# A transformer stack on one core: residual stream and output sums kept by rows

### What does this kernel compute?

```python
def rms_norm(x, w):
    y = x * lax.rsqrt(jnp.mean(x * x, axis=-1, keepdims=True) + RMS_EPS)
    return y * w
...
# layers 0 and 1 (shift, scale, gate come from c @ mod_w + mod_b)
h = rms_norm(x, norm_w[layer, s, 0]) * (1.0 + scale) + shift
y = mixer(h)            # s = 0
y = (silu(h @ w_gate) * (h @ w_up)) @ w_down     # s = 1
x = x + gate * rms_norm(y, norm_w[layer, s, 1])
...
# layers 2 and 3: the same without shift, scale and gate
h = h + rmsnorm(mixer(rmsnorm(h, pre)), post)
```

### Which lines change?

The stream `X` is held by rows: two halves of 128 rows, 1024 columns each. In the feed-forward part and the output projection the activations are now the stationary operand and the weights move, 512 columns wide. Row sums of squares come from ScalarE's own accumulation, and the ones-matrix sums go. The normalised rows are transposed on TensorE to make `HH` and `HL`, and the products of the gated part are transposed in the same way (`tr`). The last two tiles of each output sum are used first for one half of the rows and then for the other, so that the first half's residual and next normalisation (`ends`, `begins`) are issued before the second half's. The gate rows come into `GB` by rows, with a ones-matrix product per gate block, and the side tiles are loaded in halves.

```diff
-    def ffn(sub, f):
-        for j in range(FC):
-            k = take_tile("GU")
-            emit("gu", sub, f, j, k)
-            background()
-            emit("silu", f, j, k)
-            if j:
-                emit("parted", f, j - 1)
...
-        for m in range(KC):
-            for half in range(2):
-                k = take_tile("DN")
-                emit("dn", f, m, half, k)
-            emit("ydn", sub, f, m, k)
...
+    def lines_of(n):
+
+        m = n - STAG
+        return [(t, (0, 1)) for t in range(m)] + [(t, (q,)) for q in range(2) for t in range(m, n)]
+
+    def sums(sub, n, ks=None, between=None):
...
+            emit("acc", sub, t, n, tile[t], qts, ks)
...
+            if t == n - 1 and qts == (0,):
+                ends(sub, 0)
+
+    def ends(sub, qt):
+        emit("rms", 2 * sub + 1, qt)
+        emit("residual", sub, qt)
+        if sub < 7:
+            emit("rms", 2 * sub + 2, qt)
+            emit("xn", sub + 1, qt)
+        else:
+            emit("store", qt)
+
+    def begins(sub, qt):
+        emit("xt", sub, qt)
+        emit("ht", sub, qt)
...
+    def ffn(sub, f):
+        begins(sub, 0)
+        ks = []
+        for j in range(NG):
+            if j == 0:
+                ks = [take_tile("GU", 1), take_tile("GU", 0)]
+                for half in range(2):
+                    emit("gu", sub, f, j, half, ks[half], (0,))
+                ends(sub - 1, 1)
+                begins(sub, 1)
+                for half in range(2):
+                    emit("gu", sub, f, j, half, ks[half], (1,))
+                background()
+            else:
+                k = take_tile("GU")
+                emit("gu", sub, f, j, 0, k, (0, 1))
+                emit("tr", f, j - 1)
+                emit("parted", f, j - 1)
+                background()
+                k = take_tile("GU")
+                emit("gu", sub, f, j, 1, k, (0, 1))
+                background()
+            emit("silu", f, j, st["use"] - 1)
...
     def mixer_cd(sub):
+        begins(sub, 0)
+        ends(sub - 1, 1)
+        begins(sub, 1)
         drain(proj_T("cd", 0, CD_PRE, True, (0, 1, 2, 3)), proj_M("cd", 0, 1, (2, 3)))
...
+                elif step == "acc":   # TensorE, output sums
...
+                                i = mm3(banks[b][:, :], hi[:, kc, t], lo[:, kc, t], h[:, c], l[:, c], first, last)
...
+            def rms(n, qt):           # ScalarE
...
+                    lane.sq = up(e.activation(SQ[:, :], src, ACT.Square, accum_out=stat(n, qt, half)), s_sq,
+                                 (n, qt, half))
```

More of the change, by code:

```diff
@@ L100, in mods, with o_tiles @@
     def mods(layer, sub, a, b):
-        return [(("mod", layer, sub), "T", chunks(256 * i, 2), False) for i in range(a, b)]
+        return [(("mod", layer, sub), "MD", i, False) for i in range(a, b)]
+    def o_tiles(name, n):
+        for m in range(n // 2):
+            out.append((name, "O", m, True))
     def ffn(gate, up, down, off):
-        for j in range(FC):
-            out.append(((gate, up), "GU", (j, off), True))
-        for m in range(KC):
+        for j in range(NG):
             for half in range(2):
-                out.append((down, "DN", (m, half), True))
+                out.append(((gate, up), "GU", (j, half, off), True))
+        o_tiles(down, FC)
     out += mods(0, 0, 0, 8)
@@ L173, in wait_ge, with up @@
             self.e.wait_ge(sem, n)
-    def up(self, ins, sem, key=None):
+    def up(self, ins, sem, *keys):
         ins.then_inc(sem, 1)
         n = self.n[sem.name] = self.n.get(sem.name, 0) + 1
-        if key is not None:
-            self.table[sem.name, key] = n
+        for key in keys:
+            if key is not None:
+                self.table[sem.name, key] = n
         return sem, n
@@ L196, with block_of, is_gate, spread @@
 NSPLIT = len(SPLIT)
+ACC_TILE = [0, 2, 3, 5, 6, 7]
 FIRST_SIDE = 6
+STAG = 2
+def block_of(n):
+    return ACC_TILE[n] if n < FIRST_SIDE else 8 + n - FIRST_SIDE
+def is_gate(n):
+    return block_of(n) % 12 >= 8
 def schedule():
     o = []
-    st = {"use": 8, "split": 0, "acc": 0, "side": 0, "half": 0, "g": 0, "hold": False}
-    waiting = []
+    st = {"use": 8, "split": 0, "acc": 0, "side": 0, "half": 0, "g": 0, "hold": False, "sub": 0}
+    waiting, gates = [], []
     def emit(*step):
         o.append(step)
+    def spread():
+        while gates:
+            emit("gmul", gates.pop(0))
+    def over():
+        n = waiting.pop(0)
+        emit("over", n)
+        if is_gate(n):
+            gates.append(n)
     def mod_half(half):
+        spread()
         emit("modv", st["acc"], half)
@@ L223, in background @@
     def background():
-        if not st["hold"] and st["side"] < len(SIDE):
+        if not st["hold"] and st["side"] < len(SIDE) and 8 + st["side"] < 12 * st["sub"] + 24:
             side_half()
@@ L240, in take_tile @@
         k = SPLIT_NO[i]
-        while st["split"] <= min(k + 2, NSPLIT - 1):
+        while st["split"] <= min(k + ahead, NSPLIT - 1):
             emit("split", st["split"])
@@ L317, in pairs, with transposed @@
             yield
-    def transposed(mix, cs=range(KC), ring=(4, 5, 6, 1, 2, 3)):
+    def transposed(mix, cs=range(KC), ring=(4, 5, 6)):
         for n, c in enumerate(cs):
@@ new lines, in sums @@
+    def sums(sub, n, ks=None, between=None):
+        tile = {}
+        for t, qts in lines_of(n):
+            if t not in tile:
+                tile[t] = take_tile("O", 2 if t <= n - STAG else 2 - (t - n + STAG))
+            emit("acc", sub, t, n, tile[t], qts, ks)
+            if between:
+                between(t)
+            if t < n - STAG and t % 2 == 1:
+                background()
[9 more added lines that the diff above has]
+            emit("store", qt)
@@ new lines, in begins, with early, between @@
+    def begins(sub, qt):
+        emit("xt", sub, qt)
+        emit("ht", sub, qt)
+    def early(sub):
+        if sub < 3:
+            last = need(12 * sub + 19)
+            emit("modulate", sub + 1, last)
+        elif sub == 3:
+            need(12 * sub + 11)
+    def ffn(sub, f):
+        begins(sub, 0)
+        ks = []
+        for j in range(NG):
+            if j == 0:
[15 more added lines that the diff above has]
+                emit("gu", sub, f, j, 1, k, (0, 1))
+                background()
+            emit("silu", f, j, st["use"] - 1)
+        emit("tables",)
+        def between(t):
+            if t == 1:
+                emit("tr", f, NG - 1)
+                emit("parted", f, NG - 1)
+            if t == 6:
+                early(sub)
+        sums(sub, NG, None, between)
@@ L356, in mixer_ab @@
+    def out_proj(mix, sub, ks):
+        early(sub)
+        sums(sub, KC // 2, ks)
     def mixer_ab(sub):
+        for qt in range(2):
+            emit("ht", sub, qt)
         st["hold"] = True
@@ L492, in schedule @@
         if j == 4:
-            emit("xstats", 0)
+            for qt in range(2):
+                emit("rms", 0, qt)
+                emit("xn", 0, qt)
+                emit("xt", 0, qt)
             emit("lookup",)
@@ L520, with build @@
 ORDER = schedule()
-ACC_TILE = [0, 2, 3, 5, 6, 7]
-def build(nc, wall, xin, vecs, consts, onehot, sinks, table, gup, out, scratch):
+def build(nc, wall, xin, vecs, rows, consts, onehot, sinks, table, gup, out, scratch):
     ctx = ExitStack()
@@ L542, in build @@
         Y = sb("Y", [128, KC, S])
-        RS = sb("RS", [128, S])
-        LN = sb("LN", [128, S])
-        SQ = [sb(f"SQ{i}", [128, S]) for i in range(2)]
+        SQ = sb("SQ", [128, 512])
+        ST = sb("ST", [128, 128])
+        GB = [sb(f"GB{i}", [128, D]) for i in range(2)]
+        MBN = sb("MBN", [128, 2, 256])
         VEC = sb("VEC", [128, NV])
@@ L550, in build @@
         MOD = sb("MOD", [128, 24])
-        SIDER = [sb(f"SIDER{i}", [128, TW]) for i in range(MRING)]
+        SIDER = [sb(f"SIDER{i}", [128, TW // 2]) for i in range(MRING)]
         ACC = [[sb(f"ACC{i}{j}", [128, 256]) for j in range(2)] for i in range(2)]
-        G4 = sb("G4", [128, 8])
         COL = sb("COL", [128, 1])
@@ L603, in build @@
             SMH = sb("SMH", [128, 40], F, ph)
+            AT = [sb(f"AT{i}", [128, 384], F, ph) for i in range(2)]
             POOLS["hy", 0] = POOLS["hy", 1] = att_pool("hy", ph)
@@ L768, in project @@
                     for kc in range(KC):
-                        lane.wait_ge(*at(s_hl, (lane.sub, kc)))
+                        for qt in range(2):
+                            lane.wait_ge(*at(s_hl, (lane.sub, qt, kc // 4)))
                         for x in range(parts):
@@ L817, in tensor @@
                     free[7] = [(s_modu, a[0])]
[L818 to L824, removed]
+                elif step == "xt":
+                    sub, qt = a
+                    lane.wait_ge(s_con, 16)
+                    for half in range(2):
+                        b = x_bank(sub, qt, half)
+                        claim(b)
+                        lane.wait_ge(*at(s_xn, (sub, qt, half)))
```

(159 more changed lines are left out.)

397 lines of the change are left out of this document (148 added, 249 removed).

### What did one profiled run look like?

How to read it: one execution, slowest core, us unless ns; L and a number is a source line. 1 busy time by engine, 2 the same in 40 slices (tenths; PEclk the granted TensorE clock), 3 DMA queues, 4 the chain that set the end, 5 groups by cost and what they waited for, 6 DMA issues and landing times.

```text
span 1590.2 us, 25790 instructions
## 1 busy us (share of the span) xinstructions
PE 1459.1 (92%) x10884; PEld 1382.1 (87%) x10884; DVE 924.5 (58%) x1622; ACT 664.6 (42%) x1084; POOL 1.9 (0%) x8
## 2 busy tenths in 40 slices
PE   7789989999989888999999888899998888899997
PEld 6768778999978887999988788799997877799996
DVE  3677957776567565655455564655445555555543
ACT  1433344434344434444434354544434445544441
POOL 0000000000000000000000000000000000000000
PEclk9788888999989889999999899999999988999999
DMA  7736534675536442554453222344453332255441
GB/s 322 247 134 225 186 133 159 256 258 191 210 127 235 162 155 105 206 179 157 164 184 129 97 105 82 108 184 177 147 194 133 121 106 74 86 185 186 145 171 56
DMA packets 41055, 257.77 MB, mean 162 GB/s; under 512 B 4571, under 2 KB 6779, under 8 KB 16364
## 3 DMA queue, kind: packets, MB, share of 16 engines
q1 hardware_dynamic: 40080, 253.48, 44.3%
q10 hardware_dynamic: 764, 2.38, 0.4%
q0 software_dynamic: 96, 0.26, 0.1%
HBM read 254.76 MB, written 1.08 MB: 161 GB/s over the span
## 4 chain that ended last, share of the span: by engine, by line
PE 80%; DVE 11%; ACT 6%; issue 2%; DMA 1%; DVEq 0%; ACTq 0%
PE bank L727 22%; PE bank L728 21%; PE bank L729 21%; PE bank L740 14%; DVE wl L1378 2%; ACT wh L1180 2%; DVE ACC L1381 1%; DVE Y L1381 1%; PE bank L873 1%; DMA raw<-wall 1%; PE bank L896 1%; DVE SIDER L1378 1%; ACT SQ L1092 1%; DVE ab_s L1526 0%; PE bank L840 0%
## 5 line engine op out<-in xcount | busy, mean ns | idle before, releaser
L1378 DVE TENSOR_TENSOR wl<-raw,wh 128x2048 fp32r<-128x2048 f32 (+3 forms) x213 | 437.4, 2054 | 341.1 <-ACT wh L1180 340.8
L727 PE MATMUL bank<-HH,wh 128*128 128x256 f32 x2080 | 605.7, 291 | 25.1 <-DVE HL L1381 14.4
L728 PE MATMUL bank<-HL,wh 128*128 128x256 f32 x2080 | 597.6, 287 | 0.0
L729 PE MATMUL bank<-HH,wl 128*128 128x256 f32 x2080 | 597.2, 287 | 0.0
L727 PEld LDWEIGHTS bank<-HH,wh 128*128 128x128 f32 x2080 | 407.8, 196 | 29.6 <-issue 28.4
L728 PEld LDWEIGHTS bank<-HL,wh 128*128 128x128 f32 x2080 | 407.5, 196 | 1.2 <-issue 0.5
L729 PEld LDWEIGHTS bank<-HH,wl 128*128 128x128 f32 x2080 | 407.0, 196 | 0.3
L1180 ACT ACTIVATE wh<-raw 128x2048 fp32r<-128x2048 f32 (+3 forms) x213 | 364.7, 1713 | 70.9 <-PE bank L729 59.7
L727 PE MATMUL bank<-AH,wh 128*128 128x256 f32 x704 | 202.6, 288 | 0.0
L729 PE MATMUL bank<-AH,wl 128*128 128x256 f32 x704 | 198.1, 281 | 0.0
L728 PE MATMUL bank<-AL,wh 128*128 128x256 f32 x704 | 197.9, 281 | 0.0
(11 more groups left out here) (222 smaller groups left out, 1446.5 us busy)
## 6 DMA issues: line engine op xcount, KB each, us to landing
raw<-wall SPq DMA_DIRECT2D x150, 1024.0 KB, 4.8
raw<-wall SPq DMA_DIRECT2D x64, 704.0 KB, 4.1
SIDER<-wall SPq DMA_DIRECT2D x40, 1024.0 KB, 5.9
raw<-wall SPq DMA_DIRECT2D x6, 512.0 KB, 3.7
BIAS<-scratch SPq DMA_DIRECT2D x1, 2048.0 KB, 9.7
raw<-wall SPq DMA_DIRECT2D x2, 576.0 KB, 3.6
X<-xin ACTq DMA_DIRECT2D x1, 1024.0 KB, 9.9
out<-X SPq DMA_DIRECT2D x1, 1024.0 KB, 3.9
```

The source lines that it names most:

```text
L727: e.matmul(o, lh, rh, start=first, stop=False, skip_group_check=True)
L728: e.matmul(o, lh, rl, start=False, stop=False, skip_group_check=True)
L729: return e.matmul(o, ll, rh, start=False, stop=last, skip_group_check=True)
L1378: return e.tensor_tensor(o, x, y, op)
```

### How long did it take before?

| | |
|---|---|
| median of three runs | 1591.64 us (1588.37 to 1593.59) |
| profiled execution, its own time | 1591.97 us |
| its span | 1590.2 us |
| TensorE matmul busy | 1459.1 us (92%), 10884 instructions |
| TensorE weight load busy | 1382.1 us (87%), 10884 instructions |
| VectorE busy | 924.5 us (58%) |
| ScalarE busy | 664.6 us (42%) |
| mean granted clock of TensorE | 0.934 |
| chain that ended last | PE 80%, DVE 11%, ACT 6%, issue 2%, DMA 1% |

### What happened to the run time?

The edit cost 1.3% of the run time.

The changed kernel takes 1610.97 us (median of four runs, 1608.29 to 1614.11) where the kernel before takes 1590.83 us. The ratio is 1.0127, with a 95% interval of 1.0098 to 1.0156: slower by 1.3%. The prediction of 1550 us, 1512 to 1586, was wrong in its direction. The profiled execution took 1614.11 us, with a span of 1612.4 us.

A forecast was written before the change was run, and what follows sets the result against it. The prediction took TensorE to bound the kernel inside the feed-forward sums. Bodies gain about 56 us, three boundaries before mixers lose 21, the end saves 4: about 40 us off, to 1550 us, range 1512 to 1586.

The forecast's parts named there:

- the gain of matmuls 512 columns wide: Feed-forward sums and output projections: 7,104 matmuls of 256 columns become 3,552 of 512, saving 46 to 92 us, taken as 60.
- The sums: Feed-forward and output sums, the bodies between boundaries: wider matmuls and removed statistics, less added transposes, gain about 56 us.
- the statistics: Within the output sums: half of 128 ones-matrix sums go, at an estimated 0.43 us of TensorE each, saving 24 us.
- new transposes: Feed-forward parts: 176 added transposes of products cost 37 us at the chain's rate, taken as 28 since some may run faster.
- the 46 us that the forecast took for its lowest: Widened matmuls: saving if the 13 ns beyond the columns stay with each instruction.
- Before a feed-forward part its first two tiles hide most of the second half: no gain.: Boundaries ahead of feed-forward parts: the next tiles' work covers most of the second half's chain, so time stays unchanged.
- The boundaries ahead of mixers: Three boundaries: the first projection wants both halves, so nothing hides the second; some 21 us each, 7 more than before.
- The end: End of the kernel: saves 4 us.
- The way named for the other side: 13 ns stay, transposes cost 37 us, serial half chains 8 us more at every boundary: about 1632 us; slower given 0.08.

### Why was the prediction wrong?

The forecast was 1550 us, faster by 40; the kernel took 1610.97, slower by 20. The main cause of the slowdown is an order of issue that the forecast overlooked. In each of the four feed-forward parts the split of the third gate/up weight tile stood in ScalarE's queue behind an activation that waits for the whole first column block, so TensorE stood up to 4.7 us for it and came back at half the clock. With that one split issued sooner, and nothing else altered, the kernel took 1583.38 us: 27.6 us back, more than the whole slowdown. The term of the sum that was missed by most is the gain of matmuls 512 columns wide: put at 60 us, measured at 28.4.

Point by point:

- **The sums.** The forecast gave them 56 us less: 60 for width, 24 for the statistics, less 28 for new transposes. (At its 0.43 us a sum, half of the 128 sums of statistics would be 27.5 us, not 24.) They came out some 27 us shorter: 7 in gate/up in steady state, 9.1 in the down sums, 10.8 in the output projections. The mechanism was right, but the width was put far too high. With the same matmuls cut into blocks of 256 columns the kernel took 1639.41 us, 28.4 more, and that is all that width gave. It is less even than the 46 us that the forecast took for its lowest, a gain of 13 ns for each of 3,552 matmuls: in the down sums a matmul of 512 columns takes 234 ns, 2 less than two of 256. The 176 transposes of products, put at 28 us, follow each other every 109 ns; each four lengthen a block by 0.46 us (11.36 against 48 x 227 ns), some 20 us in all.
- **"Before a feed-forward part its first two tiles hide most of the second half: no gain."** This step failed at the tile behind these two, which was not thought of at all. Instead of nothing, the four starts lost some 22 us; with the split of that tile issued sooner they cost some 3.5 us less than before, in the profiled executions. Its own reason was half right. The first two tiles' products for one half are 24 matmuls of 227 ns, 5.4 us (8.0 as they ran, half of them at the lower clock), while the second half's chain needed 12.3 us in the third part, from its squares to the last `HL`: TensorE still waited 3.4 us for it there. Nor did the chain have to start so late, as its instructions stood in the queues behind the first half's. With the second half's residual issued ahead of the first half's `HH` and `HL` (on top of early split and idle products, whose counts changed too) the kernel fell from 1567.52 to 1550.34 us, some 5 us of it at these starts and 9 ahead of the mixers.
- **The boundaries ahead of mixers** were put at 21 us each, 7 more than before. They took 15.4 to 16.6, against 13.5 to 14.5 before: 5.6 us in all where 21 were forecast. That error helped the forecast.
- **The clock was not in the sum.** Before, the statistics kept TensorE at work in the gap behind the third feed-forward part, and the projections behind it began at 120 ns a matmul. After, TensorE is idle there for 9.4 us at a stretch, and its first 24 matmuls ran at a granted clock of 0.50, 213 ns each. The Trainium skill describes such a fall of the clock in gaps (TensorE: Matmul & The Clock Gate, HAM oscillation — how this bites in real kernels), and this trace agrees. Given products that nobody reads in the same gaps, the kernel took 1593.83 us, 17.1 us less, with the late split still in it. But that gap is the only one of the three ahead of a mixer that the projections left at full clock: behind the other two they began at 213 ns before the change as well. An estimate from the two traces, adding up how much longer the matmuls with `wh` and `wl` took wherever their steps were 1.3 to 2.2 times those at full clock: the lower clock cost them 30 us before and 52 after, and 18 of the 22 more lie in gate/up. Whether the kernel before would gain from such products too was not tried.
- **The mixers themselves** were taken as untouched and took 26.5 us more, 7.0 of them in the start of the kernel and the first. In the other three, idle products gave back 10 us of 19.5 and more banks for the transposes of attention outputs 8 more, when added to early split and idle products; little of these 8 is seen in the transposes themselves (1 us in the second mixer). Of the 7 us of the first mixer and the start, 4.2 are lost ahead of its first projection. In the trace before, that began at 51.31 us, right behind the first chunk's `HL`; after, at 55.53, when four chunks' `HL` were there for both halves of the rows. No run took that apart.
- **The end** gained 4.9 us, as forecast (4).

The way named for the other side, dearer transposes and serial chains at every boundary, to 1632 us, was nearer to the result, and rightly doubted the width, but had the wrong place for the rest: the transposes cost some 20 us and not 37, and the half-by-half end itself pays. With both halves used at once at the end of a sum the kernel took 1646.87 us, 35.9 more.

The change's larger idea is sound. With the third split sooner, idle products in the gaps, the second half's chain sooner and two more banks it took 1548.22 us, 2.8% below the kernel before: what the forecast had promised, after four repairs.

### What carries over to other kernels?

When work is cut in halves to hide a chain, write down every engine's queue around the seam, not only the chain: an instruction that waits for TensorE, standing ahead of the split of the next weights, costs a stall that no busy time announces, and moving one step in the order may be worth more than the rewrite. And ask of work that is taken off TensorE in a gap what it did for the clock: here small products in a wait bought 16 to 17 us.

### What did the runs show of the hardware that was not expected?

Going from 256 to 512 columns gained 13 ns a pair for one operand and next to nothing for another, in the same kernel. Two successive steps of the changed kernel, first with `HH` and `HL` (the parts of the normalised rows) as stationary operand, then with `AH` and `AL` (those of the gated products):

```profile
1038.52 0.39 PE L828 MATMUL bank<-wh,HH 128*128 128x512 f32 x1
1038.74 0.39 PE L829 MATMUL bank<-wl,HH 128*128 128x512 f32 x1
...
1221.57 0.39 PE L828 MATMUL bank<-wh,AH 128*128 128x512 f32 x1
1221.80 0.39 PE L829 MATMUL bank<-wl,AH 128*128 128x512 f32 x1
```

The median step is 227 ns in the first and 234 ns in the second, over some 2400 and 1050 matmuls, and with blocks of 256 it is 120 and 118 ns. The 512 columns take 213 ns at 2.4 GHz. Why the down sums pay more at 512 wide, with the same shapes and types, is open; no run moved `AH` and `AL` elsewhere. The Trainium skill (TensorE: Matmul & The Clock Gate, Wait — 56ns, not 53.3ns?) gives 215.7 ns from start to start for back-to-back matmuls of 512 columns. These products of float32 parts, with a new stationary operand each time, didn't reach it.
